# Three edits in an eight-core float32 block: identity matmuls at the start, subtractions moved to GpSimd, and two weight units left unsplit at the end

## The chip, the cores and the metric

The kernel runs as one program on all 8 cores of one Trainium2 chip (two dies of four cores). Each core computes the output of 64 of the 512 tokens and reads every weight itself; the cores don't talk to each other. The metric is the device time of the slowest core, in microseconds (us), as the median of several executions.

## The reference

One block with x of 512 tokens by 2048 features, all float32:

```python
u = rms_norm(h, norm_mix_g[l])
proj = u @ w_in[l]
(rx, rgate, q, k, v, iq, ik, iw, gate_a, gate_b) = jnp.split(proj, SPLIT_OFFSETS, axis=-1)
xc = causal_depthwise_conv(rx, conv_w[l], conv_b[l])
ya = rg_lru(xc, ...) * jax.nn.gelu(rgate)
yb = dsa_sparse_attention(q, k, v, iq, ik, iw, slopes)   # top 128 keys by an index score
mixed = (jax.nn.sigmoid(gate_a) * (ya @ w_branch_rnn[l])
         + jax.nn.sigmoid(gate_b) * (yb @ w_branch_attn[l]))
h = h + mixed @ w_out[l]
u = rms_norm(h, norm_mlp_g[l])
h = h + jnp.square(jax.nn.relu(u @ w_mlp_up[l])) @ w_mlp_down[l]
return rms_norm(h, norm_final_g)
```

The MLP is 2048 by 8192 and back, so `w_mlp_up` and `w_mlp_down` are 64 MB each of the 265 MB that every core reads.

## The kernel before

**Units.** All weights come as units of 128 partitions by 2048 float32 (1 MB; a few are smaller), listed in `UNITS` in the order of work. `make_steps` (L71) writes that order out: a plan by hand (`PLAN`) up to the attention, then the projections `wo`, `up` and `dn`. `dn` has 4 blocks of output columns (`i`), each of 16 units (`part`). `unit` (L98) appends a step, ages the delayed steps (`due`), and behind the last part of a block it adds `evac` at once and `turn`, `use`, `use2`, `use3` after lags of 2, 3, 4 and 5 units. `END` (L156) is the last unit, `("dn", 3, 15)`.

**Splitting.** A float32 weight unit is split into a rounded part and a rest, both of type float32r: ScalarE copies `raw` to `w_hi` (`hi`, L474), VectorE subtracts to get `w_lo` (`lo`, L718), and TensorE multiplies with both. In the units where a core only needs its own 64 tokens, the stationary operand holds the rounded part of the 64 tokens in its first 64 columns and their rest in the other 64, the moving operand is 512 columns of the weight, and there are two matmuls for each 128 rows (L1137 with `w_hi`, L1138 with `w_lo`). The result has two halves in its 128 partitions, which a matmul with `fold` adds: `evac` copies the bank to SBUF (L564), and `turn` multiplies it (L1152 for `dn`, plain float32, 512 columns). Units of the kinds `k` and `v` (`DIRECT`) are not split: they go as plain float32 straight from `raw` (L1059, L1069). Where a matmul is plain float32, the trace has two records for it.

**Queues.** SyncE issues all weight DMAs in the order of the units (L426), each when the matmuls of the unit that last held its slot are done (`place_free`, a wait on `unit_done`). ScalarE and VectorE convert 3 or 4 units ahead (`converted_by`). The very last unit comes in four pieces of 512 columns, and its cast (L464), subtraction (L706) and matmuls go piece by piece (`piece_in`, `piece_hi`, `piece_lo`).

**The start.** SyncE fetches the constants, the four 128-token tiles of x (`xt`) and then the weights, the first of which is unit 0 (`w_ik`). For each tile ScalarE sums squares (L484) and takes the root (L486), and VectorE scales (L754). TensorE transposes 128 by 128 blocks into banks 1 to 7 (`feature`, L1023). For the first 7 of the 16 features it does this tile by tile. For features 7 to 15 it waits until VectorE has finished with feature f-6 (`feat_lo`), transposes four blocks, and then does the three matmuls of one feature of unit 0 (`first_unit`, L1030 to L1032; the matmuls are in `three`, L1017 to L1019). ScalarE makes the rounded feature (L493) and VectorE its rest (L761). In the same queues, ScalarE casts unit 0 ahead of feature 0 and unit 1 ahead of feature 10 (L489, L491), and VectorE subtracts unit 0 ahead of feature 0 and unit 1 ahead of feature 11 (L757, L759). GpSimd waits for all features and then clears two tiles (L450).

**The end.** Behind unit `END`: `evac` (L564), `turn` (L1152), VectorE adds to `h` (L847), ScalarE sums squares (L615), VectorE reduces (L978), ScalarE takes the root (L676), VectorE inverts (L980), both scale halves of the output (L680, L984, L988), and SyncE writes them out (L442).

Of the kernel before, what the change touches and what calls it, by code (L numbers as in the profile page):

```python
# [5 lines left out]
F32 = mybir.dt.float32  # L6
# [44 lines left out]
OPEN_BANKS, PU_BANKS, TURN_BESIDE = (0, 1, 2, 6), (2, 6, 7), (4, 7)  # L51
PU_RING = 8
DIRECT = ("k", "v")
K_BANKS = (0, 1, 2)
# [16 lines left out]
def make_steps():  # L71
# [26 lines left out]
    def unit(kind, i=0, part=0):  # L98
        steps.append(("unit", count[0], kind, i, part))
        count[0] += 1  # L100
        due()
        if kind in PARTS and kind not in ("xu", "v") and part == PARTS[kind] - 1 or kind == "iw":
            do(("evac", kind, i))
            for lag, name in zip(lags.get(kind, (2, 3, 4, 5)), ("turn", "use", "use2", "use3")):
                after(lag, name, kind, i)
            if kind == "wo":
                after(2, "turn_u2", i)
                after(2, "use_u2", i)
# [39 lines left out]
    flush()  # L148
    do(("finish",))
    return steps  # L150
# [4 lines left out]
LAST_UNIT = {(kind, i): n for n, (kind, i, part) in enumerate(UNITS)}  # L155
END = len(UNITS) - 1  # L156
PIECES = [slice(c, c + WIDE) for c in range(0, UNIT, WIDE)]
R = 148
# [45 lines left out]
def split(n):  # L204

    return UNITS[n][0] not in DIRECT

# [6 lines left out]
def place_banks():  # L214


    place, rank, uses, turn_of, ranks = {}, {}, [0] * 8, {}, {"turn": 0, "misc": 0}

    def take(pool, banks, key):
        b = banks[turn_of.get(pool, 0) % len(banks)]  # L220
        turn_of[pool] = turn_of.get(pool, 0) + 1
        place[key] = (b, uses[b])
        uses[b] += 1
        if pool in ranks:
            rank[key] = ranks[pool]
            ranks[pool] += 1

    misc, turning = MISC_BANKS, TURN_BANKS
    for st in STEPS:
        if st[0] == "unit":  # L230
            _, n, kind, i, part = st
            if kind == "wo":
                turning = TURN_BESIDE
            if kind == "bd":
                for c in (2 * i, 2 * i + 1):
                    for gate in range(2):

                        if c % 2 == 0 or gate == 0:
                            take("misc", misc, ("gate", c, gate))
                        else:  # L240
                            take("all", F_BANKS, ("gate", c, gate))
            elif kind == "k":
                for j in range(2):
                    take("k", K_BANKS, ("k", i, j))
            elif kind == "xu":
                for f in range(4 * part, 4 * part + 4):
                    take("pu", PU_BANKS, ("pu", f))
            elif part == 0 and kind == "ba":
                take("open", (3, 5, 6, 7), (kind, i))
            elif part == 0 and (kind == "wo" or kind == "up" and i in (2, 3)):  # L250
                take("open", OPEN_BANKS, (kind, i))
            elif part == 0:
                take("all", F_BANKS, (kind, i)) if kind in ("ik", "rx", "v") else take("own", T_BANKS, (kind, i))
        elif st[0] in ("turn", "index_sum", "turn_u2"):
            take("turn", turning, st)
        elif st[0] == "index":
            take("misc", misc, st)
        elif st[0] in ("scores", "pt"):
            take("misc", SCORE_BANKS, st)
    return place, rank  # L260
# [7 lines left out]
def build(nc):  # L268
# [66 lines left out]
    def par(row, c):  # L335
# [17 lines left out]
    piece_in = [sem(f"piece_in{j}") for j in range(len(PIECES))]  # L353
    piece_hi, piece_lo = sem("piece_hi"), sem("piece_lo")
    hi_ready, lo_ready, unit_done = sem("hi_ready"), sem("lo_ready"), sem("unit_done")
    drained = [sem(f"drained{b}") for b in range(8)]
    turn_done, misc_done = sem("turn_done"), sem("misc_done")
    x_sq, x_root, x_rs, x_norm, feat_t, feat_hi, feat_lo, own_lo = (sem(n) for n in (
        "x_sq", "x_root", "x_rs", "x_norm", "feat_t", "feat_hi", "feat_lo", "own_lo"))
    sp_step, sp_exp, zeroed = sem("sp_step"), sem("sp_exp"), sem("zeroed")  # L360
# [84 lines left out]
    @block.gpsimd  # L445
    def _(pool):

        pool.wait_ge(feat_t, KD)
        for v in (iq_hi, iq_lo):
            pool.memset(v[:].bitcast(F32), 0.0).then_inc(zeroed, 1)  # L450
# [3 lines left out]
    def _(act):  # L454
        A = nc.scalar

        def hi(n):

            slot, use, _before = RAW_PLACE[n]
            if n == END:  # L460
                place_free(act, n, HI_PLACE)
                for j, c in enumerate(PIECES):
                    act.wait_ge(piece_in[j], 16)
                    A.copy(w_hi[HI_PLACE[n][0]][:, c], raw[slot][:, c]).then_inc(piece_hi, 1)  # L464
                return
            act.wait_ge(raw_in[slot], 16 * (use + 1))
# [7 lines left out]
            A.copy(w_hi[HI_PLACE[n][0]][:, 0:width(n)], raw[slot][:, 0:width(n)]).then_inc(hi_ready, 1)  # L474


        act.wait_ge(const_in, 16)
# [9 lines left out]
        for f in range(KD):  # L487
            if f == 0:
                hi(0)  # L489
            if f == 10:  # L490
                hi(1)  # L491
            act.wait_ge(feat_t, f + 1)
# [108 lines left out]
        def use2(kind, i):  # L601
# [11 lines left out]
            elif kind == "dn":  # L613
                act.wait_ge(drained[b], use + 1)
                A.activation(h_junk[0:OWN, :], h[0:OWN, WIDE * i:WIDE * i + WIDE], ACT.Square,  # L615
                             accum_out=sq3[0:OWN, i:i + 1]).then_inc(f_sq, 1)
# [52 lines left out]
        def use_u2(q):  # L669
            b, use = PLACE["turn_u2", q]  # L670
            act.wait_ge(drained[b], use + 1)
            A.copy(u2[:, 4 * q:4 * q + 4, 0:OWN], act_sq[:, q % 2].rearrange("p (c n) -> p c n", c=4)).then_inc(u2_hi_ok, 1)

        def finish():
            act.wait_ge(f_ss, 1)
# [8 lines left out]
                "k_out": k_out, "expo": expo, "pt_out": pt_out, "pu_out": pu_out, "yb_out": yb_out,  # L684
                "mlp_root": mlp_root, "use_u2": use_u2, "finish": finish}
        converted = 2
# [10 lines left out]
    def _(dve):  # L697
        V = nc.vector

        def lo(n):  # L700

            slot, w = RAW_PLACE[n][0], width(n)
            if n == END:
                for j, c in enumerate(PIECES):
                    dve.wait_ge(piece_hi, j + 1)
                    V.tensor_tensor(w_lo[slot][:, c], raw[slot][:, c], w_hi[HI_PLACE[n][0]][:, c].bitcast(F32),  # L706
                                    ALU.subtract).then_inc(piece_lo, 1)
                return
            dve.wait_ge(hi_ready, SPLIT_RANK[n] + 1)
            if UNITS[n][0] == "xu":  # L710
# [44 lines left out]
        for f in range(KD):  # L755
            if f == 0:
                lo(0)  # L757
            if f == 11:
                lo(1)  # L759
            dve.wait_ge(feat_hi, f + 1)  # L760
# [204 lines left out]
        def use_u2(q):  # L965
# [8 lines left out]
                            ALU.subtract).then_inc(u2_lo_ok, 1)  # L974

        def finish():
            dve.wait_ge(f_sq, 4)
# [15 lines left out]
                "yb_out": yb_out, "mlp_ss": mlp_ss, "mlp_rs": mlp_rs, "use_u2": use_u2,  # L993
                "finish": finish}
        converted = 2
# [10 lines left out]
    def _(pe):  # L1006
# [20 lines left out]
        def first_unit(k):  # L1027

            wh, wl = (v.rearrange("p (k n) -> p k n", k=KD) for v in (w_hi[HI_PLACE[0][0]][:], w_lo[RAW_PLACE[0][0]][:]))
            pe.wait_ge(lo_ready, 1)  # L1030
            pe.wait_ge(feat_lo, k + 1)
# [3 lines left out]

        pe.wait_ge(const_in, 16)
        for t in range(TT):
            pe.wait_ge(x_norm, t + 1)
# [12 lines left out]
        def direct(w, kind, i, part):  # L1051
# [19 lines left out]
            ins.then_inc(unit_done, 1)  # L1071

        def unit(n, kind, i, part):
            if n == 0:
                return
            w = width(n)
            slot, use, _before = RAW_PLACE[n]
            if kind in DIRECT:
                pe.wait_ge(raw_in[slot], 16 * (use + 1))
                direct(raw[slot], kind, i, part)  # L1080
                return
            if n < END:
                pe.wait_ge(lo_ready, SPLIT_RANK[n] + 1)
            wh, wl = w_hi[HI_PLACE[n][0]][:, 0:w], w_lo[slot][:, 0:w]
            if kind in ("ik", "rx"):

                dst = free((kind, i))
                wh, wl = (v.rearrange("p (k n) -> p k n", k=KD) for v in (wh, wl))
                for k in range(KD):
                    ins = three(dst[:], wh[:, k], wl[:, k], u_hi[:, k], u_lo[:, k], k == 0, k == KD - 1)  # L1090
                ins.then_inc(unit_done, 1)
# [20 lines left out]
            else:  # L1112
# [18 lines left out]
                wh, wl = (v.rearrange("p (k n) -> p k n", k=count) for v in (wh, wl))  # L1131
                last = part == PARTS.get(kind, 1) - 1
                for kk in range(count):
                    k = count * part + kk
                    if n == END:
                        pe.wait_ge(piece_lo, kk + 1)
                    T.matmul(dst[:, 0:cols], a[:, k], wh[:, kk], start=k == 0, stop=False)  # L1137
# [153 lines left out]
```

## Time and profile before

| what | value |
|---|---|
| median of 3 executions | 905.49 us (903.72 to 909.44) |
| profiled execution, device time | 915.25 us |
| its span on the slowest core (7), first to last instruction | 913.4 us |
| spans of all cores | 899.5, 910.0, 904.0, 911.1, 908.4, 900.9, 905.0, 913.4 us |
| DMA traffic of core 7 | 265.69 MB, mean 291 GB/s |
| matmul (PE) / VectorE (DVE) / ScalarE (ACT) / GpSimd (POOL) busy | 770.0 / 668.7 / 600.1 / 2.0 us |

Times are microseconds from the first instruction of the core. PE is TensorE's matmuls, PEld its weight loads; L718 is line 718 of the kernel before; an arrow reads "written from".

### The profile page before, as it was taken

Reading aid. Unit: us, or ns where it says so; the run is one execution under the profiler, and the core shown is the slowest. Engines: PE = TensorE matmul, PEld = TensorE weight load, DVE = VectorE, ACT = ScalarE, POOL = GpSimd, SP = SyncE. Lnnn points to the kernel's source line nnn. Section 1 sums busy time; section 2 is a strip of 40 time slices with the busy share of each in tenths; the row PEclk is TensorE's granted clock in tenths of the full one; section 3 lists DMA queues with packets and bytes.
Section 4 is the critical chain, followed back from the end, with each engine's and each line's share of the span. In section 5 each row is a group of like instructions: output and inputs, shape, how many; then the busy total and the mean of one; then the engine's idle time right before and its main releaser. Section 6 shows DMA issues by size and latency. Waiting matters only on the chain.

```text
span 913.4 us, 9275 instructions; the slowest of 8 cores (899.5 to 913.4 us)
## 1 busy us (share of the span) xinstructions
PE 770.0 (84%) x3580; PEld 603.1 (66%) x3580; DVE 668.7 (73%) x520; ACT 600.1 (66%) x555; POOL 2.0 (0%) x6
## 2 busy tenths in 40 slices
PE   2899999998999899999977978899768667666774
PEld 2788887877788688888955646777546444444443
DVE  4866769789888965533177978899777777777775
ACT  5747878977653744534265868999777656566664
POOL 0000000000000000000000000000000000000000
PEclk9999999999999999999997989999999999999998
DMA  9567586769898976999999999999999999999992
GB/s 277 203 196 230 163 269 205 232 190 298 283 319 255 339 266 204 311 335 339 327 336 311 332 345 329 345 316 334 339 343 326 337 340 339 323 337 339 341 324 60
DMA packets 37883, 265.69 MB, mean 291 GB/s; under 512 B 4240, under 2 KB 4496, under 8 KB 5904
## 3 DMA queue, kind: packets, MB, share of 16 engines
q1 hardware_dynamic: 37552, 264.58, 88.0%
q8 instruction: 29, 0.48, 0.2%
q10 hardware_dynamic: 288, 0.52, 0.2%
q14 instruction: 14, 0.11, 0.0%
HBM read 264.56 MB, written 0.52 MB: 290 GB/s over the span
## 4 chain that ended last, share of the span: by engine, by line
PE 38%; DMA 33%; DVE 12%; ACT 12%; issue 4%; SPq 0%; ACTq 0%; DVEq 0%
DMA raw<-w_dn 22%; DVE w_lo L718 10%; ACT w_hi L474 8%; PE bank L1137 7%; PE bank L1017 6%; PE bank L1018 6%; PE bank L1019 6%; PE bank L1138 6%; DMA raw<-w_up 3%; PE bank L1069 3%; DMA raw<-w_ga 2%; DMA raw<-w_gb 2%; DMA raw<-w_ik 2%; PE bank L1155 1%; DMA raw<-w_rx 1%
## 5 line engine op out<-in xcount | busy, mean ns | idle before, releaser
L718 DVE TENSOR_TENSOR w_lo<-raw,w_hi 128x2048 fp32r<-128x2048 f32 (+1 forms) x229 | 512.9, 2253 | 154.6 <-ACT w_hi L474 152.4
L474 ACT CAST w_hi<-raw 128x2048 fp32r<-128x2048 f32 (+1 forms) x229 | 427.9, 1877 | 172.1 <-DMA raw<-w_dn 67.9
L1137 PE MATMUL bank<-w_hi,hid 128*128 128x512 f32 x256 | 107.3, 419 | 59.8 <-DVE w_lo L718 59.6
L1137 PE MATMUL bank<-w_hi,u 128*128 128x512 f32 x256 | 109.9, 429 | 25.0 <-DVE w_lo L718 23.8
L1137 PEld LDWEIGHTS bank<-w_hi,hid 128*128 128x128 f32 x256 | 47.9, 187 | 96.3 <-DVE w_lo L718 87.8
L1138 PE MATMUL bank<-w_lo,u 128*128 128x512 f32 x256 | 102.5, 400 | 0.0
L1137 PE MATMUL bank<-w_hi,u_with_own 128*128 128x512 f32 (+1 forms) x240 | 95.4, 400 | 6.2 <-DVE w_lo L718 6.2
L1138 PE MATMUL bank<-w_lo,hid 128*128 128x512 f32 x256 | 100.6, 393 | 0.0
L1138 PE MATMUL bank<-w_lo,u_with_own 128*128 128x512 f32 (+1 forms) x240 | 92.9, 390 | 0.0
L1137 PEld LDWEIGHTS bank<-w_hi,u 128*128 128x128 f32 x256 | 49.4, 193 | 52.9 <-DVE w_lo L718 43.2
L1137 PEld LDWEIGHTS bank<-w_hi,u_with_own 128*128 128x128 f32 x240 | 46.2, 193 | 18.6 <-DVE w_lo L718 9.7
L1017 PE MATMUL bank<-u_with_own,w_hi 128*128 128x512 f32 x144 | 57.8, 401 | 0.0
L1018 PE MATMUL bank<-u_lo,w_hi 128*128 128x512 f32 x144 | 56.8, 394 | 0.0
L1019 PE MATMUL bank<-u_with_own,w_lo 128*128 128x512 f32 x144 | 56.6, 393 | 0.0
L1138 PEld LDWEIGHTS bank<-w_lo,u 128*128 128x128 f32 x256 | 49.4, 193 | 9.8 <-issue 0.8
L1138 PEld LDWEIGHTS bank<-w_lo,hid 128*128 128x128 f32 x256 | 48.1, 188 | 8.5
L1138 PEld LDWEIGHTS bank<-w_lo,u_with_own 128*128 128x128 f32 x240 | 46.3, 193 | 8.8 <-issue 0.2
L1155 PEld LDWEIGHTS bank<-consts_sb,evac 128*128 128x128 f32 x304 | 40.0, 195 | 8.7 <-ACT evac L564 3.6
L1155 PE MATMUL bank<-consts_sb,evac 128*128 128x64 f32 x304 | 39.1, 272 | 5.2 <-ACT evac L564 3.3
L1137 PE MATMUL bank<-w_hi,mixed 128*128 128x512 f32 x64 | 29.8, 465 | 6.8 <-DVE w_lo L718 6.4
L1019 PEld LDWEIGHTS bank<-u_with_own,w_lo 128*128 128x128 f32 x144 | 27.5, 191 | 5.8
L1018 PEld LDWEIGHTS bank<-u_lo,w_hi 128*128 128x128 f32 x144 | 27.5, 191 | 5.2
(179 smaller groups left out, 954.7 us busy)
## 6 DMA issues: line engine op xcount, KB each, us to landing
raw<-w_up SPq DMA_DIRECT2D x64, 1024.0 KB, 20.0
raw<-w_dn SPq DMA_DIRECT2D x63, 1024.0 KB, 33.9
raw<-w_ga SPq DMA_DIRECT2D x16, 1024.0 KB, 9.4
raw<-w_gb SPq DMA_DIRECT2D x16, 1024.0 KB, 10.7
raw<-w_wo SPq DMA_DIRECT2D x16, 1024.0 KB, 14.4
raw<-w_rg SPq DMA_DIRECT2D x8, 1024.0 KB, 11.2
raw<-w_rx SPq DMA_DIRECT2D x8, 1024.0 KB, 9.9
raw<-w_iq SPq DMA_DIRECT2D x8, 1024.0 KB, 7.5
```

The lines of the kernel that those rows point to most:

```text
L474: A.copy(w_hi[HI_PLACE[n][0]][:, 0:width(n)], raw[slot][:, 0:width(n)]).then_inc(hi_ready, 1)
L718: V.tensor_tensor(w_lo[slot][:, 0:w], raw[slot][:, 0:w], w_hi[HI_PLACE[n][0]][:, 0:w].bitcast(F32), ALU.subtract).then_inc(lo_ready, 1)
L1017: T.matmul(dst, a_hi, b_hi, start=first, stop=False)
L1018: T.matmul(dst, a_hi, b_lo, start=False, stop=False)
L1019: return T.matmul(dst, a_lo, b_hi, start=False, stop=last)
L1069: ins = T.matmul(dst[:, OWN * j:OWN * j + OWN], w[:, WIDE * kk + P * j:WIDE * kk + P * j + P], pu[:, k % PU_RING, OWN * hd:OWN * hd + OWN] ...
L1137: T.matmul(dst[:, 0:cols], a[:, k], wh[:, kk], start=k == 0, stop=False)
L1138: ins = T.matmul(dst[:, 0:cols], a[:, k], wl[:, kk], start=False, stop=last and kk == count - 1)
L1155: ins = T.matmul(dst[:, OWN * j:OWN * j + OWN], src[:, P * j:P * j + P], fold[:, 0:OWN], start=True, stop=True)
```

## The change

It has three parts.

1. **Identity matmuls.** Right behind the wait for the constants, TensorE does 44 plain float32 matmuls of the identity with itself (128 columns each) into bank 0, ahead of the first transposes.
2. **GpSimd subtracts for units 0 and 1.** ScalarE casts each of the two in four pieces (`first`, ahead of features 0 and 8, where it was 0 and 10); GpSimd subtracts each piece once it is cast (`first_hi`, `first_lo`); VectorE no longer does. TensorE waits for the piece that it needs instead of for the whole unit.
3. **The last two units stay plain.** `("dn", 3, 14)` and `("dn", 3, 15)` are neither cast nor subtracted. TensorE multiplies the 64 tokens' hidden values, unsplit (`act_sq`, 128 by 64), with `raw` in plain float32, into bank 6 (`rest`), 4 matmuls of 512 columns for each unit. The split sum of the block ends with part 13, so `evac` comes behind unit END-2, and `turn`, with its lag of 2 units, behind unit END. A new step `last` adds bank 6 to `h` on VectorE, behind the add of the folded bank, and ScalarE's sum of squares for the last columns moves behind it.

```diff
+TAIL_PART = PARTS["dn"] - 2
+WARM = 44
...
+        last = TAIL_PART - 1 if (kind, i) == ("dn", 3) else PARTS.get(kind, 1) - 1
+        if kind in PARTS and kind not in ("xu", "v") and part == last or kind == "iw":
             do(("evac", kind, i))
...
-    do(("finish",))
+    do(("last",), ("finish",))
...
+LAST_UNIT["dn", 3] = END - 2
...
-    return UNITS[n][0] not in DIRECT
+    return UNITS[n][0] not in DIRECT and n < END - 1
...
+        for n in range(2):
+            slot = RAW_PLACE[n][0]
+            for j, c in enumerate(PIECES):
+                pool.wait_ge(first_hi, 4 * n + j + 1)
+                nc.gpsimd.tensor_tensor(w_lo[slot][:, c], raw[slot][:, c], w_hi[HI_PLACE[n][0]][:, c].bitcast(F32),
+                                        ALU.subtract).then_inc(first_lo, 1)
         pool.wait_ge(feat_t, KD)
...
+        def first(n):
+            slot = RAW_PLACE[n][0]
+            act.wait_ge(raw_in[slot], 16)
+            for c in PIECES:
+                A.copy(w_hi[HI_PLACE[n][0]][:, c], raw[slot][:, c]).then_inc(first_hi, 1)
...
         for f in range(KD):
-            if f == 0:
-                hi(0)
-            if f == 10:
-                hi(1)
+            if f in (0, 8):
+                first(f // 8)
             act.wait_ge(feat_t, f + 1)
...
         for f in range(KD):
-            if f == 0:
-                lo(0)
-            if f == 11:
-                lo(1)
             dve.wait_ge(feat_hi, f + 1)
...
+        def last():
+            b, _use = PLACE["last",]
+            dve.wait_ge(unit_done, END + 1)
+            dve.wait_ge(drained[PLACE["turn", "dn", 3][0]], PLACE["turn", "dn", 3][1] + 1)
+            V.tensor_tensor(h[0:OWN, WIDE * 3:D], bank[b][0:OWN, :], h[0:OWN, WIDE * 3:D], ALU.add).then_inc(drained[b], 1)
...
         def first_unit(k):
-            pe.wait_ge(lo_ready, 1)
+            pe.wait_ge(first_lo, k // 4 + 1)
             pe.wait_ge(feat_lo, k + 1)
...
         pe.wait_ge(const_in, 16)
+        for _ in range(WARM):
+            T.matmul(bank[0][:, 0:P], ident, ident, start=True, stop=True)
...
+        def rest(n, part):
+            slot, use, _before = RAW_PLACE[n]
+            pe.wait_ge(hid_lo, part + 1)
+            if n < END:
+                pe.wait_ge(raw_in[slot], 16 * (use + 1))
+                free(("last",))
+            dst = bank[PLACE["last",][0]][0:OWN, :]
+            for kk in range(4):
+                if n == END:
+                    pe.wait_ge(piece_in[kk], 16)
+                ins = T.matmul(dst, act_sq[:, part - TAIL_PART, OWN * kk:OWN * kk + OWN], raw[slot][:, PIECES[kk]],
+                               start=n < END and kk == 0, stop=n == END and kk == 3)
+            ins.then_inc(unit_done, 1)
```

## Rows read from the trace of the kernel before

**Rows 1.** The page: its head.
```profile
span 913.4 us, 9275 instructions; the slowest of 8 cores (899.5 to 913.4 us)
```

**Rows 2.** Windows by stage; columns: stretch, us, busy per engine, clock, DMA share, GB/s.
```profile
45.00:205.00 160.00, 156.47 (x724) 129.83 (x724) 121.49 (x102) 121.29 (x133) 0.00 (x0) 1.00 0.67 211
390.00:460.00 70.00, 70.00 (x435) 62.59 (x434) 19.55 (x19) 27.37 (x32) 0.00 (x0) 1.00 0.99 333
745.00:899.00 154.00, 107.85 (x405) 71.27 (x403) 116.96 (x56) 98.47 (x62) 0.00 (x0) 1.00 0.95 321
```

**Rows 3.** The chain that ended last, at the start; columns: start, us, what.
```profile
3.44 18.34 DMA raw<-w_ik
21.80 1.91 ACT w_hi L474
23.74 2.29 DVE w_lo L718
26.03 0.67 DVE u_lo L761
...
33.22 0.44 PE bank L1023 x4
```

**Rows 4.** The same chain, its end.
```profile
903.65 0.59 ACT evac L564
...
904.29 1.09 PE bank L1152 x2
...
905.40 0.69 DVE h L847
```

**Rows 5.** Timeline of the start; columns: start, us, engine, line, what, idle before.
```profile
22.02 1.76 PE L1023 MATMUL bank<-consts_sb,xt 128*128 128x128 f32 x7 [1.54 <-DVE xt L754]
23.61 4.99 ACT L493 ACTIVATE u_with_own<-bank,consts_sb 128x512 fp32r<-128x512 f32 x8
26.75 1.12 PE L1023 MATMUL bank<-consts_sb,xt 128*128 128x128 f32 x4 [2.98 <-DVE u_lo L761]
...
44.59 0.39 PE L1137 MATMUL bank<-w_hi,u_with_own 128*128 128x512 f32 x1
```

**Rows 6.** Single instructions, by line and tile: min/median/max ns, first and last start.
```profile
L464 ACT CAST w_hi<-raw x4: 611/614/617, 897.2 to 898.8; 128x512 fp32r<-128x512 f32 x4
L706 DVE TENSOR_TENSOR w_lo<-raw,w_hi x4: 681/682/684, 899.6 to 901.4; 128x512 fp32r<-128x512 f32 x4
L450 POOL MEMSET iq_hi<- x1: 958/958/958, 39.3 to 39.3; 128x1024 f32 x1
```

**Rows 7.** Timeline, a plain float32 matmul of 512 columns and what follows.
```profile
218.66 1.02 PE L1171 MATMUL bank<-score,consts_sb 128*128 128x512 f32 x2
...
219.76 0.40 PE L1138 MATMUL bank<-w_lo,u_with_own 128*128 128x512 f32 x1
```

**Rows 8.** Windows with PE's clock: core 7 around an idle gap.
```profile
209.90:212.44 2.54, 0.02 (x1) 0.02 (x1) 2.43 (x3) 2.54 (x4) 0.00 (x0) 1.00 0.99 316
213.80:217.20 3.40, 3.40 (x10) 2.46 (x9) 3.38 (x3) 3.25 (x5) 0.00 (x0) 0.50 0.95 277
```

**Rows 9.** The same for core 5, at its start.
```profile
16.90:20.30 3.40, 1.23 (x9) 0.75 (x7) 1.45 (x2) 2.46 (x4) 0.00 (x0) 1.00 0.92 292
20.30:26.30 6.00, 1.75 (x7) 1.35 (x7) 4.44 (x5) 5.02 (x8) 0.00 (x0) 0.50 1.03 358
```

**Rows 10.** Timeline of the last microseconds of the weights.
```profile
894.92 4.72 DVE L718 TENSOR_TENSOR w_lo<-raw,w_hi 128x2048 fp32r<-128x2048 f32 x2 [0.22 <-ACT w_hi L474]
895.41 1.91 ACT L474 CAST w_hi<-raw 128x2048 fp32r<-128x2048 f32 x1 [0.52 <-DMA raw<-w_dn]
897.22 2.17 ACT L464 CAST w_hi<-raw 128x512 fp32r<-128x512 f32 x4
898.99 0.39 PE L1138 MATMUL bank<-w_lo,hid 128*128 128x512 f32 x1
903.23 0.39 PE L1138 MATMUL bank<-w_lo,hid 128*128 128x512 f32 x1
```

More of the change, by code:

```diff
@@ L101, in unit @@
         due()
-        if kind in PARTS and kind not in ("xu", "v") and part == PARTS[kind] - 1 or kind == "iw":
+        last = TAIL_PART - 1 if (kind, i) == ("dn", 3) else PARTS.get(kind, 1) - 1
+        if kind in PARTS and kind not in ("xu", "v") and part == last or kind == "iw":
             do(("evac", kind, i))
@@ L255, in place_banks @@
             take("turn", turning, st)
+        elif st[0] == "last":
+            take("open", (6,), st)
         elif st[0] == "index":
@@ L353, in build @@
     piece_in = [sem(f"piece_in{j}") for j in range(len(PIECES))]
-    piece_hi, piece_lo = sem("piece_hi"), sem("piece_lo")
     hi_ready, lo_ready, unit_done = sem("hi_ready"), sem("lo_ready"), sem("unit_done")
@@ L357, in build @@
     turn_done, misc_done = sem("turn_done"), sem("misc_done")
-    x_sq, x_root, x_rs, x_norm, feat_t, feat_hi, feat_lo, own_lo = (sem(n) for n in (
-        "x_sq", "x_root", "x_rs", "x_norm", "feat_t", "feat_hi", "feat_lo", "own_lo"))
+    x_sq, x_root, x_rs, x_norm, feat_t, feat_hi, feat_lo, own_lo, first_hi, first_lo = (sem(n) for n in (
+        "x_sq", "x_root", "x_rs", "x_norm", "feat_t", "feat_hi", "feat_lo", "own_lo",
+        "first_hi", "first_lo"))
     sp_step, sp_exp, zeroed = sem("sp_step"), sem("sp_exp"), sem("zeroed")
@@ L459, in hi @@
             slot, use, _before = RAW_PLACE[n]
[L460 to L465, printed above, removed]
             act.wait_ge(raw_in[slot], 16 * (use + 1))
@@ L614, in use2 @@
                 act.wait_ge(drained[b], use + 1)
+                if i == 3:
+                    return
                 A.activation(h_junk[0:OWN, :], h[0:OWN, WIDE * i:WIDE * i + WIDE], ACT.Square,
@@ L672, in use_u2 @@
             A.copy(u2[:, 4 * q:4 * q + 4, 0:OWN], act_sq[:, q % 2].rearrange("p (c n) -> p c n", c=4)).then_inc(u2_hi_ok, 1)
+        def last():
+            b, use = PLACE["last",]
+            act.wait_ge(drained[b], use + 1)
+            A.activation(h_junk[0:OWN, :], h[0:OWN, WIDE * 3:D], ACT.Square, accum_out=sq3[0:OWN, 3:4]).then_inc(f_sq, 1)
         def finish():
@@ L684, in _ @@
                 "k_out": k_out, "expo": expo, "pt_out": pt_out, "pu_out": pu_out, "yb_out": yb_out,
-                "mlp_root": mlp_root, "use_u2": use_u2, "finish": finish}
+                "mlp_root": mlp_root, "use_u2": use_u2, "last": last, "finish": finish}
         converted = 2
@@ L702, in lo @@
             slot, w = RAW_PLACE[n][0], width(n)
[L703 to L709, printed above, removed]
+            dve.wait_ge(hi_ready, SPLIT_RANK[n] - 1)
             if UNITS[n][0] == "xu":
@@ L974, in use_u2, with last @@
                             ALU.subtract).then_inc(u2_lo_ok, 1)
+        def last():
+            b, _use = PLACE["last",]
+            dve.wait_ge(unit_done, END + 1)
+            dve.wait_ge(drained[PLACE["turn", "dn", 3][0]], PLACE["turn", "dn", 3][1] + 1)
+            V.tensor_tensor(h[0:OWN, WIDE * 3:D], bank[b][0:OWN, :], h[0:OWN, WIDE * 3:D], ALU.add).then_inc(drained[b], 1)
         def finish():
@@ L993, in _ @@
                 "yb_out": yb_out, "mlp_ss": mlp_ss, "mlp_rs": mlp_rs, "use_u2": use_u2,
-                "finish": finish}
+                "last": last, "finish": finish}
         converted = 2
@@ L1077, in unit @@
             slot, use, _before = RAW_PLACE[n]
+            if n >= END - 1:
+                rest(n, part)
+                return
             if kind in DIRECT:
@@ L1081, in unit @@
                 return
-            if n < END:
-                pe.wait_ge(lo_ready, SPLIT_RANK[n] + 1)
+            if n > 1:
+                pe.wait_ge(lo_ready, SPLIT_RANK[n] - 1)
             wh, wl = w_hi[HI_PLACE[n][0]][:, 0:w], w_lo[slot][:, 0:w]
@@ L1089, in unit @@
                 for k in range(KD):
+                    if n == 1 and k % 4 == 0:
+                        pe.wait_ge(first_lo, 4 + k // 4 + 1)
                     ins = three(dst[:], wh[:, k], wl[:, k], u_hi[:, k], u_lo[:, k], k == 0, k == KD - 1)
@@ L1131, in unit @@
                 wh, wl = (v.rearrange("p (k n) -> p k n", k=count) for v in (wh, wl))
-                last = part == PARTS.get(kind, 1) - 1
+                last = part == (TAIL_PART if (kind, i) == ("dn", 3) else PARTS.get(kind, 1)) - 1
                 for kk in range(count):
                     k = count * part + kk
-                    if n == END:
-                        pe.wait_ge(piece_lo, kk + 1)
+                    if n == 1:
+                        pe.wait_ge(first_lo, 4 + kk + 1)
                     T.matmul(dst[:, 0:cols], a[:, k], wh[:, kk], start=k == 0, stop=False)
```

## The prediction

> **What bounds the kernel now.** I read the spans first: the slowest core is 7, with 913.4 us between first and last instruction, and its device time is 915.25, so 1.85 us lie around the span [rows 1]. Then the windows by stage. From 45 to 205 us TensorE is busy for 156.5 of 160 us and DMA is at 0.67: TensorE sets the pace. From 390 us on DMA is at 0.99 and then 0.95 or more, while TensorE works 107.9 of the last 154 us: there the weights' arrival sets the pace [rows 2]. The DMA queue is full there because slots come free when units are done; it enters that stage earlier if TensorE gets there earlier, with the same bytes left. So what the start gives back should arrive at the end whole, and what the tail costs behind the last weights adds to it.
>
> Next the chain that ended last, at both ends. At the start it runs from the landing of `w_ik` at 21.78 us through the cast (1.91), the subtraction (2.29) and the rest of feature 0 (0.67) to TensorE at 26.75 [rows 3], which had been idle for 2.98 us, waiting for `u_lo` [rows 5]. At the end it goes from the last matmul through `evac` (0.59), the fold (1.09), the add (0.69), and the scaling to the output [rows 4].
>
> **Part 2, GpSimd subtracts (start).** VectorE's 2.29 us in front of feature 0 go. What is late next is ScalarE, which casts in four pieces in place of one. Such a piece takes 0.614 us by itself, but the four start over 1.6 us and take 2.17 together, about 0.53 each [rows 6, 10]; the whole cast lets the next instruction start after 1.81 us (21.80 to 23.61) [rows 3, 5]. So `u_hi` of feature 0 starts at 21.80 + 4 x 0.53 = 23.92 in place of 23.61. It takes about 0.69 with its completion, then VectorE 0.75: 23.92 + 0.69 + 0.02 + 0.75 + 0.04 = 25.42 for TensorE in place of 26.75. **Gain 1.33 us.** From there TensorE paces the loop by itself (2.1 us for each feature at the low clock, half of that later), and ScalarE and VectorE need some 0.7 for each. The cast of unit 1 moves from feature 10 to 8. It stands in ScalarE's queue ahead of feature 8, which can be cast only when TensorE has transposed it, near 28.4; ScalarE has done features 0 to 7 by 28.9, so feature 8 is ready at 28.9 + 2.1 + 0.7 + 0.7 = 32.4, and TensorE asks for it in front of the transposes of feature 15, at 34 or later. Hidden. Without that slack it would cost 2.1. SyncE issues nothing new; its first slots come free 1.33 earlier. GpSimd's two clears wait behind its eight pieces and are needed only near 100 us.
>
> The price of a GpSimd subtraction of 128 by 512 is not in this trace. The nearest rows are VectorE's for the same shape, 0.68 us, and GpSimd's own clear of 128 by 1024, 0.958, that is 0.48 for 512 columns; three streams of such a kind (two reads, one write) would be 1.44. I take 1.1, between them, with 0.48 and 1.44 as the ends [rows 6]. Piece 0 is cast at 22.4 and is needed when feature 7 is transposed, at 26.3: any price under 3.8 us is hidden, and with 1.1 all four are done at 26.9 while piece 3 is needed twelve features later. The Trainium skill (GPSIMD Engine Reference, Elementwise — side-by-side cycle accounting) gives 4497 ns for a GpSimd add of 128 by 2048 beside 2293 for VectorE; a quarter is an estimate of 1.12 us, and for VectorE the trace agrees with 2.29. The sum would be the same by it.
>
> **Part 1, identity matmuls.** One plain float32 matmul of 512 columns holds TensorE for 0.87 us (from 218.66 to 219.53, where its follower, 0.23 ahead of the 219.76 row, starts) [rows 7]. 128 columns: 0.22 at 2.4 GHz, 0.43 at 1.2. 44 of them take 9.7 us all fast, 18.9 all slow. They begin at 3.4 us. On this core TensorE's four transposes cost 0.44 us in the fast row [rows 3] and its seven 1.76, which is twice as much each [rows 5]: it is at 1.2 GHz until 32.85, 6.1 us after it began to work without a stop. With 6.1 us to rise here too, 14 matmuls are slow and 30 fast: 3.4 + 6.1 + 6.6 = 16.1. The seven transposes of tile 0 then end at 16.9, before tile 2 is scaled at 18.7, so nothing on the path is touched. Both ends: if the clock never rose they would end at 22.3 and 28 slow transposes (7.0 us) behind them at 29.3 in place of 23.8, 2.55 us later than the old start of 26.75; if the clock stays high to the end, the stretch to 32.85 is halved, a gain of 3.05.
>
> I take 0 for this part, since the clock should be low again when it matters. Between 16 and 25.4 us TensorE has only three bursts of 0.77 us, with gaps of some 1.6, 2.5 and 2.5 us. Core 7 shows what one gap of 2.54 us does in the middle of dense work: 1.4 us behind it 3.4 us at 0.50 of the clock [rows 8]. Core 5 shows the start itself: it was at full clock at 16.9 us, fell to 0.50 at 20.3 between the bursts, and the low stretch went on through 26.3 [rows 9]. Against this stands a rule of the Trainium skill: TensorE: Matmul & The Clock Gate (table in Why this matters for your kernels) wants a warm-up of dense matmuls and lets only longer gaps than these take the clock back, and its part on transposes says that they don't raise it. By it a warmed clock would last to the end of the stretch, rival 1 below. Core 5's rise ahead of any matmul but transposes speaks against the latter half, and the 2.54 us gap against the former.
>
> **Part 3, the last two units plain (tail).** Removed: a cast of 1.91, a subtraction of 2.29, four pieces of each, and 16 matmuls at 0.23. Added: 8 plain matmuls at 0.87 = 6.96 us in place of 16 x 0.23 = 3.68. END-2 is still split, so its last matmul ends where it did, at 899.38 (898.99 + 0.39). Unit END-1 landed at 895.4 and the last pieces were cast from 897.22 without a pause, so both units are there when TensorE comes [rows 10]. It then runs dry of nothing: 899.38 + 6.96 = 906.34, where it was 903.62 (903.23 + 0.39). The cover of the removed conversion is just this: TensorE had been waiting only 0.3 us for it between END-2 and END-1. `evac` (0.59) now runs beside, but the fold stands in TensorE's queue behind END, since its lag is two units: + 0.87 = 907.21, where the fold ended at 905.38. VectorE then adds twice in a row, the fold (0.69) and bank 6 (0.69, `last` waits for the first add): 907.25 + 0.69 + 0.03 + 0.69 = 908.66 for ScalarE's sum of squares, which started at 906.12 behind 905.40 + 0.69 [rows 4]. **Cost 2.55 us.** The bounds: a plain matmul not longer than two split ones (0.46) would make the tail 8 x 0.41 = 3.3 shorter, so -0.75 in all; at the whole recorded 1.09 of the fold each [rows 4] it would be 8 x 0.22 = 1.8 more, 4.3. I take 0.87, since L1171 has the same 512 columns in a filled queue.
>
> **The sum.** 913.4 - 1.33 + 0 + 2.55 = 914.6 for the span, with 1.85 around it 916.5 for that execution. It was 1.1% above the median of the runs, so I put the difference, +1.2, on the median: **906.7 us**.
>
> **The rivals.**
> (1) *The clock stays high from the identity matmuls on.* The gain of part 1 is then half of the slow stretch, 3.05 us: 906.7 - 3.1 = 903.6. For it: only gaps under 3 us are left, and TensorE enters them at full clock. Against it: rows 8 and 9. Chance 0.17.
> (2) *GpSimd paces the start* (the other side: clearly slower). Each piece costs p; the eight are serial from 22.4, and unit 1 can't end before 22.4 + 8p + 0.5. Unit 0 ended at 44.59 [rows 5], 43.3 after the gain, and unit 1 1.8 later, 45.1. So it decides from p = 2.8 us, and at p = 4 it costs 9.8 more: 906.7 + 9.8 = 916.5. For it: no row shows such a GpSimd instruction, and it may be held up when VectorE reads its second operand beside it. Against it: the bounds end at 1.44. Chance 0.05.
> (3) *The start's gain is lost.* The DMA stage absorbs it (a core's transfers share memory with its neighbour's, and spans of neighbours differ by up to 10 us), and the tail's cost stays: 905.5 + 2.55 = 908.0. For it: 0.99 DMA share from 390 us on. Against: the queue was not full before. Chance 0.18.
> (4) *The change does for the tail what it says*, because cast and subtraction were the wait there, and -0.75 joins -1.33: 903.4. For it: VectorE works 4.72 and then 2.49 us without a pause up to the end [rows 10]. Against it: the plain rate of rows 7. Chance 0.05.
> The forecast has the remaining 0.55.
>
> **How the numbers follow.** The terms' bounds go from -0.75 - 1.33 - 3.05 = -5.1 to 4.3 + 2.55 = +6.9 (with the gain of the start lost), so 900.4 to 912.4. The ends of all terms won't meet, and the three executions themselves spread over 903.7 to 909.4, so I leave a little off both: 901.5 to 911.5. Against 1% (9 us, about what a measurement of this kernel can tell from no change) all cases but rival 2 lie within: slower than 914.5 needs rival 2 or an unlucky median, 0.05; faster than 896.4 needs something that I don't see, 0.03; within 1%, 0.92.
>
> **What would show it.** Right: TensorE's first feature group behind the transposes near 25.4 in place of 26.75; identity matmuls ending near 16 with the clock risen under way, and low again near 25; GpSimd's pieces at about 1.1 us; the plain matmuls of the last units back to back at 0.87 with no idle time, some 7 us in all; the fold behind them and two adds of 0.69. Wrong: matmuls of unit 0 at 0.23 from the start on (rival 1), TensorE waiting for `first_lo` (rival 2), a last matmul less than 2 us later behind the landing of END-2 than before (rival 4).

## The result and the profile after

The changed kernel takes 1.0039 of the time before, with an interval of 1.0027 to 1.0051, from 21 executions of each: medians of 911.66 and 906.44 us (they hold executions in which part of the chip ran slower, which the ratio leaves out). That is +3.5 us (2.4 to 4.6) where +1.2 was forecast. Direction and class (within 1%) came out as forecast; the size did not, and 1.2 lies outside the interval. On the forecast's own base of 905.49 the ratio gives 909.0 us, inside the range of 901.5 to 911.5, where 906.7 was forecast. The profiled execution took 912.04 us, with a span of 910.1 on core 3. It is shorter than the profiled one before, so spans of single executions say nothing on the difference here; stretches inside them do.

The stages are as before: first the page's head, then two windows of the stages that [rows 2] show.

```profile
span 910.1 us, 9455 instructions; the slowest of 8 cores (897.1 to 910.1 us)
```

```profile
390.00:460.00 70.00, 70.00 (x434) 62.24 (x432) 20.62 (x18) 27.53 (x32) 0.00 (x0) 1.00 0.97 331
745.00:895.00 150.00, 106.31 (x394) 69.50 (x395) 111.25 (x54) 92.04 (x57) 0.00 (x0) 1.00 0.95 320
```

The start, from the chain that ended last (start, us, what). It answers to [rows 3]: no VectorE subtraction stands in it any more, and TensorE is released at 25.47.

```profile
3.27 18.58 DMA raw<-w_ik
...
21.87 2.18 ACT w_hi L488 x4
24.04 0.59 ACT u_with_own L504
...
24.66 0.76 DVE u_lo L769
...
25.47 1.12 PE bank L1037 x4
...
27.86 0.67 PE bank L1037 x4
...
29.24 0.44 PE bank L1037 x4
```

TensorE over the same stretch, from the timeline: the identity matmuls (L1052, two records each) end at 15.7, tiles 0 and 1 are transposed behind them at about 0.11 each, and then the idle gaps begin. Seven transposes take 0.98 at 18.43 and 1.76 at 21.81: the clock has fallen between the two.

```profile
3.63 12.03 PE L1052 MATMUL bank<-consts_sb 128*128 128x128 f32 x88 [3.63 <-DMA consts_sb<-consts]
15.50 1.69 PE L1037 MATMUL bank<-consts_sb,xt 128*128 128x128 f32 x14
18.43 0.98 PE L1037 MATMUL bank<-consts_sb,xt 128*128 128x128 f32 x7 [1.24 <-DVE xt L766]
21.81 1.76 PE L1037 MATMUL bank<-consts_sb,xt 128*128 128x128 f32 x7 [2.40 <-DVE xt L766]
```

The windows say the same (the last but two column is the granted clock): 1.00 in the second part of the identity matmuls, 0.50 from 21.4 to 28.2, 1.00 behind. The column must be read with care at the start: until the first change on record it says 1.00, low clock or not. From 3.6 to 8.0 it says 1.00, but a record of the identity matmuls takes 0.21 us there (4.37 for 21) and 0.11 behind 8.0 (7.60 for 70): the clock was low first and rose under way.

```profile
3.60:8.00 4.40, 4.37 (x21) 4.37 (x22) 2.28 (x14) 1.49 (x2) 0.00 (x0) 1.00 1.02 285
8.00:15.60 7.60, 7.60 (x70) 7.60 (x69) 4.89 (x16) 6.84 (x8) 0.00 (x0) 1.00 1.01 323
21.40:25.40 4.00, 1.76 (x7) 1.35 (x7) 1.09 (x3) 3.53 (x7) 2.83 (x3) 0.50 1.05 354
25.40:28.20 2.80, 2.73 (x10) 2.34 (x11) 2.80 (x6) 2.80 (x6) 2.13 (x2) 0.50 0.98 307
28.20:41.70 13.50, 13.50 (x76) 11.36 (x75) 11.06 (x14) 11.23 (x15) 6.89 (x6) 1.00 0.55 196
```

GpSimd's piece, by its tile: 1.29 us, and nobody waits for it.

```profile
L458 POOL TENSOR_TENSOR w_lo<-raw,w_hi x8: 1267/1286/1295, 22.6 to 33.0; 128x512 fp32r<-128x512 f32 x8
```

The tail, from the same chain. It answers to [rows 4] and [rows 10]: behind END-2's subtraction come its eight matmuls, then 7.01 us of plain matmuls without a gap, the fold, and two adds in a row.

```profile
888.95 2.30 DVE w_lo L730
...
893.41 7.01 PE bank L1100 x16
900.42 0.87 PE bank L1188 x2
...
901.31 0.69 DVE h L855
...
902.10 0.69 DVE h L988
...
902.88 0.73 ACT h_junk L690 x2
```

From the end of END-2's subtraction to the start of the sum of squares it is 902.88 - 891.25 = 11.63 us; before, it was 906.12 - 897.22 (894.92 + 2.30) = 8.90 [rows 4, 10]; 906.12 is 905.40 + 0.69 and the step to ScalarE. The tail costs 2.73, where 2.55 was forecast.

### The profile page after: what moved, and what is told of

It is laid out like the page before. It is cut to its first block, busy times and chain, and to the rows that moved or that the text cites. A ratio compares the mean times of both kernels' runs of the same rounds, so it can differ in the third digit from the quotient of the medians.

```text
span 910.1 us, 9455 instructions; the slowest of 8 cores (897.1 to 910.1 us)
## 1 busy us (share of the span) xinstructions
PE 784.2 (86%) x3668; PEld 615.7 (68%) x3668; DVE 660.6 (73%) x514; ACT 595.8 (65%) x556; POOL 12.1 (1%) x14
## 4 chain that ended last, share of the span: by engine, by line
PE 40%; DMA 32%; DVE 12%; ACT 10%; issue 4%; SPq 0%; ACTq 0%; DVEq 0%
DMA raw<-w_dn 18%; DVE w_lo L730 10%; ACT w_hi L480 7%; PE bank L1173 7%; DMA raw<-w_up 7%; PE bank L1031 7%; PE bank L1174 6%; PE bank L1033 6%; PE bank L1032 6%; PE bank L1085 3%; DMA raw<-w_ga 2%; DMA raw<-w_ik 2%; DMA raw<-w_gb 2%; PE bank L1075 2%; DMA raw<-w_rx 1%
## 5 line engine op out<-in xcount | busy, mean ns | idle before, releaser
L730 DVE TENSOR_TENSOR w_lo<-raw,w_hi 128x2048 fp32r<-128x2048 f32 x226 | 505.7, 2252 | 150.8 <-ACT w_hi L480 149.4
L480 ACT CAST w_hi<-raw 128x2048 fp32r<-128x2048 f32 x226 | 421.5, 1875 | 164.1 <-DMA raw<-w_dn 66.9
L1173 PE MATMUL bank<-w_hi,hid 128*128 128x512 f32 x248 | 104.9, 423 | 57.1 <-DVE w_lo L730 57.1
L1174 PE MATMUL bank<-w_lo,hid 128*128 128x512 f32 x248 | 98.5, 397 | 0.0
L1173 PE MATMUL bank<-w_hi,mixed 128*128 128x512 f32 x64 | 28.7, 448 | 8.5 <-DVE w_lo L730 8.1
L1075 PEld LDWEIGHTS bank<-q,raw 128*128 128x128 f32 x256 | 31.1, 200 | 1.7 <-DVE k_lo L932 1.2
L1075 PE MATMUL bank<-q,raw 128*128 128x64 f32 x256 | 31.1, 282 | 1.0 <-DVE k_lo L932 1.0
```

The lines of the kernel that those rows point to most:

```text
L730: V.tensor_tensor(w_lo[slot][:, 0:w], raw[slot][:, 0:w], w_hi[HI_PLACE[n][0]][:, 0:w].bitcast(F32), ALU.subtract).then_inc(lo_ready, 1)
L1075: ins = T.matmul(dst[:, OWN * (f % 8):OWN * (f % 8) + OWN], w[:, P * f:P * f + P], q[:, i], start=True, stop=True)
L1174: ins = T.matmul(dst[:, 0:cols], a[:, k], wl[:, kk], start=False, stop=last and kk == count - 1)
```

## The experiments

The runs were made on three chips, each beside the kernel before on the same chip. "Unit 1 starts at" is the start of unit 1's first matmul, as mean over the 8 cores of the profiled execution; the kernel before has one profile only, and the same start (e3, e5, e10) has unit 1 at 43.3, 42.4 and 41.7 on the three chips, so differences of 1 us in this column count only between runs on one chip (e1 to e4, e5 to e8, e9 to e12). "Cores 0 to 5" is the difference of the mean span of these six cores, over the runs that the ratio uses, with two standard errors. I use it because on two of the chips cores 6 and 7 were throttled in another way (last section). For the changed kernel's first comparison the column stays empty: its partner's spans are on record for one execution only. Kernels that touch only the start or only the end differ from the kernel before as the diffs show.

| run | parts | ratio (95% interval) | cores 0 to 5, us | unit 1 starts at, us |
|---|---|---|---|---|
| (before) | | 1 | | 44.0 |
| (changed) | 1, 2, 3 | 1.0039 (1.0027 to 1.0051) | | 42.6 |
| e1 | 3 | 1.0024 (0.9998 to 1.0050) | +2.5 (1.3) | 44.2 |
| e2 | 1, 2 | 0.9992 (0.9969 to 1.0015) | -1.1 (1.3) | 43.0 |
| e3 | 2 | 0.9995 (0.9965 to 1.0025) | -1.3 (1.7) | 43.3 |
| e4 | 1 | 1.0024 (1.0003 to 1.0046) | +1.5 (1.1) | 44.5 |
| e5 | 2, 3 | 0.9982 (0.9965 to 0.9999) | +0.8 (1.1) | 42.4 |
| e6 | 1, 2, 3, fold early | 1.0018 (0.9991 to 1.0045) | +0.9 (1.0) | 42.4 |
| e7 | 1, 2, gaps filled | 0.9929 (0.9902 to 0.9956) | -3.3 (1.0) | 41.0 |
| e8 | 150 identity matmuls | 1.0190 (1.0159 to 1.0222) | +16.3 (1.2) | 58.3 |
| e9 | 1, 2, 3 | 1.0019 (0.9987 to 1.0052) | +2.1 (1.1) | 42.5 |
| e10 | 2, 3 | 1.0017 (0.9989 to 1.0044) | +1.4 (1.2) | 41.7 |
| e11 | as e7 | 0.9922 (0.9898 to 0.9946) | -3.0 (1.0) | 41.4 |
| e12 | 2, gaps filled | 0.9951 (0.9925 to 0.9976) | -2.6 (1.4) | 40.7 |

**e1, the tail alone.** The diff is against the changed kernel, cut; GpSimd's loop is out again as well, and VectorE subtracts for units 0 and 1.

```diff
-WARM = 44
+WARM = 0
...
-            if f in (0, 8):
-                first(f // 8)
+            if f == 0:
+                hi(0)
+            if f == 10:
+                hi(1)
```

> Part 3 alone (last two units plain, nothing changed at the start). Theory A (the start's 1.3 us reach the end, the tail costs 2.7): +2.7 us, ratio 1.0030. Theory B (the start's gain is lost in the DMA stage, so the whole measured +3.5 is the tail's): 1.0030 to 1.0039 too, but start_only then at 1.0000. Theory C (the tail does not cost what the trace shows, and the identity matmuls or GpSimd cost at the start): ratio at or under 1.0015. In the trace: from the end of the last full subtraction to the first output DMA 14.3 us where the kernel before has 11.6.

Measured 1.0024 and +2.5 us on cores 0 to 5, so the tail's price arrives. Its chain on core 1 is that of the changed kernel (subtraction ending at 895.07, sum of squares at 906.70, 11.63 us apart; its first output DMA is 14.3 behind, as expected):

```profile
892.76 2.31 DVE w_lo L719
...
897.22 7.01 PE bank L1093 x16
904.23 0.87 PE bank L1177 x2
905.13 0.69 DVE h L848
...
905.92 0.69 DVE h L981
...
906.70 0.73 ACT h_junk L679 x2
```

**e2, e3, e4: the start's parts, together and alone**, all with the end as before: `rest` and `last` are out again, and `piece_hi` and `piece_lo` back. e3 has `WARM = 0`; e4 has the casts and subtractions where they were.

> Parts 1 and 2 (identity matmuls, GpSimd subtracts for units 0 and 1), the last units split as before. Theory A: -1.3 us, ratio 0.9986. Theory B: ratio 1.0000, though TensorE's group behind the transposes still starts near 25.4 instead of 26.75. Theory C: above 1.0010.

> Part 2 alone, no identity matmuls. Theory A: -1.3 us, ratio 0.9986, and the clock rises 3 to 6 us behind the first feature group as in the kernel before; the same as start_only, if the identity matmuls do nothing. Theory B: 1.0000. Theory C: if GpSimd is the cost, above 1.0010.

> Part 1 alone: 44 identity matmuls, VectorE subtracts as before. Theory A: 0 us, ratio 1.0000, clock low again before 26.7 us. If a warmed clock lasted to the stretch behind 26.7: -2 to -3 us, 0.997 to 0.998. Theory C: if these matmuls cost, above 1.0010.

Their intervals are too wide for terms of 1 us. The places in the trace and the six cores say more, with little room to spare: GpSimd's part -1.3 us (1.7), the identity matmuls no gain at all, and perhaps a cost (+1.5 on six cores, 1.0003 at the lowest by the ratio). Nothing at the start shows such a cost: on the same chip unit 1 starts 0.3 us later with them in e4 than in e1, 0.3 earlier in e2 than in e3, and as early in e6 as in e5 (in e9 it is 0.8 later than in e10). So theory C stayed open, and e5, e9 and e10 were made for it.

**e5, the changed kernel without the identity matmuls; e6, with the fold one unit earlier.**

```diff
-WARM = 44
+WARM = 0
```

```diff
-            for lag, name in zip(lags.get(kind, (2, 3, 4, 5)), ("turn", "use", "use2", "use3")):
+            for lag, name in zip((1, 2, 3, 4) if (kind, i) == ("dn", 3) else lags.get(kind, (2, 3, 4, 5)), ("turn", "use", "use2", "use3")):
```

> The changed kernel without its 44 identity matmuls (parts 2 and 3). Theory A (tail +2.7, GpSimd -1.1, identity 0): +1.6 us against before, ratio 1.0018, and the same as the changed kernel. Theory C (the identity matmuls cost 1 to 2 us by themselves, e4): also 1.0018 here, but the changed kernel then at 1.003 to 1.004, as it was measured; unit 1 starts on the mean core 0.3 to 0.5 us earlier than with them.

> The changed kernel with the fold one unit earlier in TensorE's queue (between the two plain units), so that VectorE's add of the folded bank lies beside the last plain unit and only one add is left behind the last matmul. Theory A (the tail's stretch is one chain: 7 us of plain matmuls, fold, two adds): the stretch from the last full subtraction's end to the first output DMA falls from 14.3 to 13.6 us, ratio 0.0008 under the changed kernel's. If the two adds aren't on the chain: 14.3 unchanged.

e5's ratio, 0.9982, missed all that was expected of it, though cores 0 to 5 give +0.8 (1.1), not against 1.6. Most of the excess is core 7's, 6.9 us faster on the mean than in the kernel before (core 6 was 2.6 slower), on a chip where that pair was throttled. e6's shape is as expected. From core 6's timeline: the fold lies between the plain units, its add beside the second, and one add is left. The stretch to the output DMA is 919.08 - 905.56 = 13.5 us (forecast 13.6, against 14.3). The time of the whole can't tell 0.8 us.

```profile
907.64 3.65 PE L1100 MATMUL bank<-raw,act_sq 128*64 128x512 f32 x8
...
911.12 1.02 PE L1188 MATMUL bank<-evac,consts_sb 128*64 128x512 f32 x2
911.98 3.60 PE L1100 MATMUL bank<-raw,act_sq 128*64 128x512 f32 x8
912.18 0.68 DVE L855 TENSOR_TENSOR h<-bank,h 64x512 f32<-64x512 f32 x1 [6.64 <-PE bank L1188]
915.62 0.68 DVE L988 TENSOR_TENSOR h<-bank,h 64x512 f32<-64x512 f32 x1 [2.75 <-PE bank L1100]
```

**e7, the gaps filled; e8, the start delayed.** e7 is e2 with more identity matmuls; e8 is the kernel before with 150 of them in front.

```diff
+FILL = (0, 5, 10, 11)
...
             for f in range(7):
                 feature(f, t)
+            for _ in range(FILL[t]):
+                T.matmul(bank[0][:, 0:P], ident, ident, start=True, stop=True)
```

> Parts 1 and 2 with the last units split as before, and 5, 10 and 11 more identity matmuls behind the transposes of token tiles 1, 2 and 3, so that TensorE has no idle gap over 1 us between 3.6 and 25.4 us. Theory A (a gap of 2 us or so takes the clock back; with none it stays at 2.4 GHz): the matmuls of unit 0 take 0.23 us from the first on, unit 1 starts near 40.5 us on the mean core (before: 44.0), ratio 0.9960 if that reaches the end. If identity matmuls don't hold the clock: unit 1 at 42.9 as in e2. Theory B (the DMA stage absorbs what the start gives): unit 1 at 40.5, ratio 1.0000.

> The kernel before with 150 identity matmuls in front (nothing else changed): unit 1 starts near 55 to 57 us in place of 44, some 12 us later, with the clock high throughout unit 0. Theory A (a shift of the start arrives at the end whole): ratio 1.012 to 1.014. Theory B (absorbed in the DMA stage): under 1.004.

In e7 the clock stays up on all eight cores, from a rise at 6.6 to 9.4 us to beyond 41. In core 0's timeline the first two groups of transposes behind tile 3 start at 26.01 and 27.19, 1.18 us apart with three matmuls of unit 0 between them; in the changed kernel's chain above they start at 25.47 and 27.86, 2.39 apart.

```profile
17.78 1.28 PE L1056 MATMUL bank<-consts_sb 128*128 128x128 f32 x10
19.65 0.98 PE L1035 MATMUL bank<-consts_sb,xt 128*128 128x128 f32 x7 [0.59 <-DVE xt L770]
20.47 2.40 PE L1056 MATMUL bank<-consts_sb 128*128 128x128 f32 x20
22.71 0.93 PE L1035 MATMUL bank<-consts_sb,xt 128*128 128x128 f32 x7
23.47 2.62 PE L1056 MATMUL bank<-consts_sb 128*128 128x128 f32 x22
26.01 0.66 PE L1035 MATMUL bank<-consts_sb,xt 128*128 128x128 f32 x4
26.42 0.47 PE L1029 MATMUL bank<-u_with_own,w_hi 128*128 128x512 f32 x1
...
27.19 0.60 PE L1035 MATMUL bank<-consts_sb,xt 128*128 128x128 f32 x4
```

Unit 1 starts 3.0 us earlier than in the profile of the kernel before (1.4 earlier than in e5 and e6 on the same chip) and the mean of cores 0 to 5 ends 3.3 earlier; in e8 it starts 14.3 later and they end 16.3 later. A shift of the start arrives whole or more, in both directions, and theory B (rival 3) falls; this fits the prediction's account that the full DMA queue of the late stage begins when the slots come free. e8's 16.3 (1.2) on 14.3 is more than whole, and its ratio is above what was expected. A base for unit 1 from another chip can make up for 1 us of it; the rest I can't explain.

**e9 to e12, four on one chip.** e12 is e7 with `WARM = 0`.

> The changed kernel itself, beside the next three on one chip. If it is slower than the same kernel without identity matmuls (e10) by 1 us or more, these cost something that the start does not show; ratio then 1.003 to 1.004 against before. If they cost nothing, both come out alike, near 1.0015 by the sum of the tail's 2.7 and the start's -1.3.

> Parts 2 and 3 again. By the sum of the terms 1.0015 to 1.0018; by what e5 gave 0.998. If the identity matmuls cost 1 to 2 us, 0.001 to 0.002 under e9.

> The kernel of e7 again. If a shift of the start arrives whole: unit 1 starts 3 us earlier, ratio 0.9965 or less; e7 gave 0.9929, on a chip where one pair of cores ran at 0.81 of the clock for part of the time, so less is expected on a chip without that: 0.995 to 0.997.

> e7 without the first 44 identity matmuls: only the 5, 10 and 11 behind the transposes of tiles 1, 2 and 3. TensorE is then busy without a longer pause only from about 16 us on; if the clock rises within 6 us of that and the filled gaps hold it, it is high at 25.4 and unit 1 starts near 41 us as in e7. If the early 44 cost by themselves, this one is faster than e11 by 1 us; if the clock isn't up at 25.4, unit 1 starts near 42.5 and the ratio is 0.998.

e9 and e10 are alike (1.0019 and 1.0017), so in the whole time the identity matmuls cost nothing here that can be told from zero; both are what the terms add up to (2.7 - 1.3 = 1.4 us, 1.0015). e11 repeats e7: 0.9922, the fastest kernel of the study with e7, 0.8% under the one before and about 1% under the changed one on the same chip.

Its trace also shows what the filling can't do. On core 6 the last tile of x came late, and TensorE sat idle for 2.10 us behind the second filling. The clock was at 0.50 from 25.2 to 28.7, the third filling ran at half speed in front of the real work (4.25 us, where core 0's took 2.62 in e7 above), and the first feature group started at 29.35; on the other seven cores, which had gaps of up to 1.4 us and kept the clock, it was 25.3 to 27.4. Unit 1 started at 44.4 on core 6 and at 40.2 to 42.3 on the others. Filler matmuls are a fixed number, and the gap isn't.

```profile
19.95 2.40 PE L1056 MATMUL bank<-consts_sb 128*128 128x128 f32 x20
24.44 1.03 PE L1035 MATMUL bank<-consts_sb,xt 128*128 128x128 f32 x7 [2.10 <-DVE xt L770]
25.27 4.25 PE L1056 MATMUL bank<-consts_sb 128*128 128x128 f32 x22
29.35 0.60 PE L1035 MATMUL bank<-consts_sb,xt 128*128 128x128 f32 x4
```

e12 shows on core 6 how late the warm-up may come: without the 44, the clock rises between the transposes at 15.90 (slow) and the second filling, and is up when unit 0 starts. Unit 1 starts at 40.7, so the early 44 aren't needed; that they cost is not shown, as e12 isn't faster than e11.

```profile
15.90 1.76 PE L1035 MATMUL bank<-consts_sb,xt 128*128 128x128 f32 x7 [0.40 <-DVE xt L770]
17.45 2.34 PE L1056 MATMUL bank<-consts_sb 128*128 128x128 f32 x10
19.59 1.36 PE L1035 MATMUL bank<-consts_sb,xt 128*128 128x128 f32 x7
20.79 2.40 PE L1056 MATMUL bank<-consts_sb 128*128 128x128 f32 x20
```

## Why the prediction was right or wrong

- **GpSimd's subtractions: -1.33 forecast.** TensorE was released at 25.47 (forecast 25.42, before 26.75), and unit 1 starts 1.4 us earlier on the mean core in the changed kernel. The piece took 1.29 us, not 1.1, and lay hidden, far from the 2.8 at which it would have decided: rival 2 is out. The Trainium skill's figure (GPSIMD Engine Reference, Elementwise — side-by-side cycle accounting) gave an estimate of 1.12 by a quarter of its 2048 columns; the trace has 14% more than that for 512.
- **Identity matmuls: 0 forecast.** They end at 15.7 (forecast 16.1), the clock rises under way, falls in the gaps and is low from 21.4 to 28.2: on this core gaps of 1.2 and 2.4 us between short bursts were enough to lose it, and rival 1 did not come true. By the Trainium skill (TensorE: Matmul & The Clock Gate, Why this matters for your kernels), which lets only longer idle gaps than these take the clock back, it would have stayed high; the trace decides against that. e7 shows that the idea was sound and the place wrong: beside kernels on the same chip, filled gaps bring unit 1 forward by 1.4 us on one (41.0 against 42.4 in e5 and e6) and by 0.3 to 1.8 on the other (41.4 and 40.7 in e11 and e12 against 41.7 in e10 and 42.5 in e9). Against the part on transposes of the same page of the Trainium skill stands core 5's rise on transposes alone [rows 9]; its third group took 0.99 us for seven, where the first took 1.73.
- **The tail: +2.55 forecast, 2.73 measured**, term by term: 7.01 us of plain matmuls (6.96), fold 0.87, two adds with 0.1 us and not 0.03 ahead of the second. Rival 4 is out.
- **Arrival at the end: whole, as forecast**, and rival 3 is out (e7: 3.3 on 3.0 us; e8: 16.3 on 14.3, which is more than whole).
- **The sum: +1.2 forecast, +3.5 (2.4 to 4.6) measured.** This is the step that failed: I took the three terms for all there is. They add up to 2.73 - 1.4 = 1.3 in the trace as well. e9 on another chip measured +1.7, and its interval (-1.2 to +4.8) holds both 1.3 and 3.5. Some 0.5 us of the rest I can place, though not explain: device time less the longest span is 2.34 us on the mean of the changed kernel's runs, where it was 1.85 in the profiled execution before and, on the mean of each chip, 1.83 to 1.85 in the kernel before in the experiments. It is 2.10 to 2.15 in e2, e4, e6 and e9, the other kernels with 44 identity matmuls and open gaps behind them, and 1.79 to 1.89 in all without them (e1, e3, e5, e10, e12) or without the gaps (e7, e8, e11). So the sum left out a cost of the identity matmuls that lies outside the slowest core's span: 0.3 us in each of the three pairs that differ by them alone (e2 and e3, e4 and before, e9 and e10). The other 1.7 stays open. Within the spans the same pairs give +0.2, +1.5 and +0.7 us on cores 0 to 5, each with an error of 1 us or more: always to the slow side, but clear of zero in e4 alone. And as the kernel before has the spans of one execution only beside the changed kernel's, nothing tells whether all its cores ended 3 us later or only the slowest.

## What to carry to other kernels

A warm-up paid here only where the idle gaps between it and the stretch that needs the clock were filled: put the filler matmuls into the gaps, just ahead of that stretch, and look in the traces of all cores whether the first real matmuls are fast. Count what is at stake: some 2 us of 905, and on a core whose data came late the fillers stood in front of the work. Taking a conversion off other engines doesn't help where the engine behind it must then do more than it had waited: 8 plain matmuls at 0.87 us against 16 split ones at 0.23 cost 3.3 us on TensorE, which had waited only 0.3 us for the conversion. And an add that follows a sum split over two banks belongs ahead of the last matmul in the queues, not behind it.

## What the runs showed of the hardware

Two of the chips (those of e5 to e8 and of e9 to e12) had a third level of the granted clock, which no core shows in the profiles of the kernel before, the changed kernel or e1 to e4. In e11, core 6 ran dense matmuls at 1.00, then 15.1 us at 0.81, and again 1.00; the matmul's record grew from 389 to 433 ns (first the windows, then the lines of 64 to 98 us and of 99 to 113).

```profile
63.50:98.70 35.20, 35.20 (x161) 29.26 (x160) 21.78 (x18) 24.17 (x25) 0.00 (x0) 1.00 0.64 220
98.70:113.80 15.10, 15.10 (x63) 12.74 (x62) 13.20 (x11) 10.23 (x11) 0.00 (x0) 0.81 0.36 125
```

```profile
L1030 PE MATMUL bank<-u_lo,w_hi 128*128 128x512 f32 x32 | 12.5, 389 | 0.0
...
L1030 PE MATMUL bank<-u_lo,w_hi 128*128 128x512 f32 x14 | 6.1, 433 | 0.0
```

It came most often on cores 6 and 7 together, less on 0 to 3, and on 4 and 5 in e5 alone. This level is told of in the Trainium skill (TensorE: Matmul & The Clock Gate, the peak-current note in Seeing it yourself) for a whole die; here a pair of cores had it without its die. On their mean, cores 6 and 7 gained 7.4 us in e7 and 6.8 in e11, twice the others' 3.3 and 3.0, with a mean clock 0.005 and 0.006 higher than in the kernel before (0.9594 against 0.9542, and 0.9648 against 0.9587). One of these two is the slowest core in nearly every execution on both chips, so these ratios are better than the start's gain of 3 us by itself, which is 0.3%. Why that pair gained more stays open. It is not shown that the filled kernel meets the third level less: in the profiles core 6 had it for 45 us in e11 against 91 in e9, e10 and e12, but for 122 in e7 against 106 in e5 and e8.
